# Router logits in two terms and a new order of small TensorE jobs ahead of the first expert

## The edit

The logits' last chunk is the product with the old residual plus the product with `rsb`, the addend; the addition to `hT` waits until TensorE has read the old one (`residual_read`). The last chunk of `u32` is made and turned after the choice. The turn of the residual `(0, 1)` goes ahead of the wait for the choice, `(1, 1)` behind the counting; the totals get a bank and a signal of their own (`tot`); the subtraction `tokens_low(0, 1)` moves behind the one-hot. The filler matmuls are taken out. The first gather runs high and low part of one half, then of the other. The late buffer's load also waits for the squares. Banks are dealt out anew.

```diff
@@ -322,14 +322,15 @@
 
         else:
             pl.add("lg", 3)
+            for t in range(2):
+                pl.add(("ht", t, 0), 4 + 2 * t)
+            pl.add(("ht", 0, 1), 1)
+            pl.add("cum", 3)
+            pl.add("tot", 0)
             pl.add(("ut", 0, 1), 5)
             pl.add(("ut", 1, 1), 7)
-            for t in range(2):
-                pl.add(("ht", t, 0), 4 + 2 * t)
-            pl.add("cum", 3)
-            add("n2ss", bank=2)
-            for t in range(2):
-                pl.add(("ht", t, 1), 5 + 2 * t)
+            pl.add(("ht", 1, 1), 2)
+            add("n2ss", bank=1)
     return pl
 
 
@@ -620,6 +621,7 @@
         top_done = sem("top_done")
         topx = sem("topx")
         nsum_done = sem("nsum_done")
+        residual_read = sem("residual_read")
         sel_done = sem("sel_done")
         flag_done = sem("flag_done")
         tok_hi = sem("tok_hi")
@@ -904,6 +906,7 @@
                     sp.wait_ge(filled, B[1, "wo", (7, 6, 4)[PLACE[n] - RING_PLACE]].ready())
                 elif PLACE[n] == LATE:
                     sp.wait_ge(filled, B["ht", 1, 1].ready())
+                    sp.wait_ge(nsq_done, 4 * KD)
                 elif PLACE[n] == END:
                     sp.wait_ge(out_done, 16)
                 if i == len(ids):
@@ -1461,10 +1464,15 @@
                             chunk(2, m, 0)
 
 
+            def hidden(t, hf):
+
+                take(B["ht", t, hf], acc[:, t, hf * 512:hf * 512 + 512], cols=slice(0, 512))
+
+            hidden(0, 0)
+            hidden(1, 0)
+            hidden(0, 1)
             tokens_high(1)
-            for hf in range(2):
-                for t in range(2):
-                    take(B["ht", t, hf], acc[:, t, hf * 512:hf * 512 + 512], cols=slice(0, 512))
+            hidden(1, 1)
 
             def spread_out(last, g):
 
@@ -1928,9 +1936,11 @@
                     dve.tensor_tensor(rsb[:, c0:T], bank(b, cols=slice(c0, T)), rr[:, c0:T], ALU.mult)\
                        .then_inc(emptied[b.bank], 1)
                     dve.wait_ge(emptied[b.bank], b.before + 1)
+                    if l and m == KD - 1:
+                        dve.wait_ge(residual_read, 1)
                     dve.tensor_tensor(hT[:, m, c0:T], hT[:, m, c0:T], rsb[:, c0:T], ALU.add).then_inc(h_done, 1)
                     dve.wait_ge(h_done, KD * (2 * l + 1) + m + 1)
-                    if l:
+                    if l and m < KD - 1:
                         dve.tensor_scalar(u32[:, m, c0:T], hT[:, m, c0:T], col("norm_ffn_g", l, m), None, ALU.mult)\
                            .then_inc(u_done, 1)
                     if m < SPL:
@@ -2037,15 +2047,20 @@
             dve.wait_ge(sel_done, 1)
             last = con[:, C_LAST:C_LAST + 2].rearrange("p (t o) -> p t o", o=1).to_broadcast([P, 2, NE])
             link(dve.scalar_tensor_tensor(wtok[:, :, :], sel[:, :, 0:NE], 1.0, last, ALU.subtract, ALU.mult))
-            tokens_low(0, 1)
+            dve.tensor_scalar(u32[:, KD - 1, NMETA:T], hT[:, KD - 1, NMETA:T], col("norm_ffn_g", 1, KD - 1), None, ALU.mult)\
+               .then_inc(u_done, 1)
 
             b = B["cum"]
             dve.wait_ge(filled, b.ready())
-            link(dve.tensor_tensor(pos[:, :, 0:NE], ps[:, b.bank, 0:2 * NE].rearrange("p (t e) -> p t e", t=2),
-                                   wtok[:, :, :], ALU.add))
+            dve.tensor_tensor(pos[:, :, 0:NE], ps[:, b.bank, 0:2 * NE].rearrange("p (t e) -> p t e", t=2),
+                              wtok[:, :, :], ALU.add).then_inc(emptied[b.bank], 1)
+            dve.wait_ge(emptied[b.bank], b.before + 1)
             hot(0, 0, pos, TOK * CAPS[0]).then_inc(hot_done, 1)
-            link(dve.tensor_copy(cnt[:, 1, :], ps[:, b.bank, 2 * NE:3 * NE]))
-            dve.engine_nop().then_inc(emptied[b.bank], 1)
+            b = B["tot"]
+            dve.wait_ge(filled, b.ready())
+            dve.tensor_copy(cnt[:, 1, :], ps[:, b.bank, 0:NE]).then_inc(emptied[b.bank], 1)
+            dve.wait_ge(emptied[b.bank], b.before + 1)
+            tokens_low(0, 1)
             b = B[1, "n2ss"]
             dve.wait_ge(filled, b.ready())
             dve.tensor_scalar(rv[:, 3:5], ps[:, b.bank, 0:2], 1.0 / D, EPS, ALU.mult, ALU.add).then_inc(var_done, 1)
@@ -2567,10 +2582,12 @@
                     pe.wait_ge(h_done, KD * (2 * l + 1) + c + 1)
                     for t in range(2):
                         lead, n = TILES[t + 1]
-                        q = pe.matmul(ps[:, b.bank, t * NE:(t + 1) * NE], hT[:, c, lead:lead + n], rw[:, c, :],
-                                      start=(c == 0 and t == 0), stop=(c == KD - 1), skip_group_check=True)
-                    if c == KD - 1:
-                        q.then_inc(filled, 1)
+                        pe.matmul(ps[:, b.bank, t * NE:(t + 1) * NE], hT[:, c, lead:lead + n], rw[:, c, :],
+                                  start=(c == 0 and t == 0), stop=False, skip_group_check=True)
+                    turned_chunk(c)
+
+                def turned_chunk(c):
+
                     pe.wait_ge(u_done, c + 1)
                     for t in range(2):
                         b = B["ut", t, c // 4]
@@ -2580,6 +2597,21 @@
                         q = pe.transpose(ps[:, b.bank, c % 4 * P:c % 4 * P + P], u32[:, c, lead:lead + n], ident)
                         if c % 4 == 3:
                             q.then_inc(filled, 1)
+
+                def last_chosen():
+
+                    b, added = B["lg"], B[1, "wo", KD - 1]
+                    for t in range(2):
+                        lead, n = TILES[t + 1]
+                        q = pe.matmul(ps[:, b.bank, t * NE:(t + 1) * NE], hT[:, KD - 1, lead:lead + n], rw[:, KD - 1, :],
+                                      start=False, stop=False, skip_group_check=True)
+                    q.then_inc(residual_read, 1)
+                    pe.wait_ge(emptied[added.bank], added.before + 1)
+                    for t in range(2):
+                        lead, n = TILES[t + 1]
+                        q = pe.matmul(ps[:, b.bank, t * NE:(t + 1) * NE], rsb[:, lead:lead + n], rw[:, KD - 1, :],
+                                      start=False, stop=True, skip_group_check=True)
+                    q.then_inc(filled, 1)
 
                 pe.wait_ge(rnlo, l + 1)
                 for m in halves:
@@ -2603,7 +2635,7 @@
                     if l and m:
                         chosen(m - 1)
                 if l == 1:
-                    chosen(KD - 1)
+                    last_chosen()
                 else:
                     def group(banks, s, per, i, emp):
                         steps = [(m, range(KD)) for m in range(4)]
@@ -2670,34 +2702,31 @@
                     q = pe.transpose(ps[:, b.bank, c * P:(c + 1) * P], hT[:, 4 * hf + c, lead:lead + n], ident)
                 q.then_inc(filled, 1)
 
-            spare = B[1, "wo", 5]
-
-            def unused(n):
-
-                for _ in range(n):
-                    pe.matmul(ps[:, spare.bank, 0:P], ident, ident, start=True, stop=True, skip_group_check=True)
-
             hidden_state(0, 0)
             hidden_state(1, 0)
+            pe.wait_ge(h_done, 4 * KD)
+            hidden_state(0, 1)
             b = B["cum"]
             fill(pe, b)
-            pe.wait_ge(emptied[spare.bank], spare.before + 1)
-            unused(3)
             pe.wait_ge(sel_done, 1)
             before = con[:, C_LT:C_LT + P]
             every = one[:, :].to_broadcast([P, P])
             pe.matmul(ps[:, b.bank, 0:2 * NE], before, sel[:, :, 0:NE], start=True, stop=False, skip_group_check=True)
-            pe.matmul(ps[:, b.bank, 0:NE], every, sel[:, 1, 0:NE], start=False, stop=True, skip_group_check=True)
+            pe.matmul(ps[:, b.bank, 0:NE], every, sel[:, 1, 0:NE], start=False, stop=True, skip_group_check=True)\
+                .then_inc(filled, 1)
+            b = B["tot"]
+            fill(pe, b)
             for t in range(2):
-                q = pe.matmul(ps[:, b.bank, 2 * NE:3 * NE], every, sel[:, t, 0:NE], start=False, stop=True, skip_group_check=True)
+                q = pe.matmul(ps[:, b.bank, 0:NE], every, sel[:, t, 0:NE], start=not t, stop=t == 1)
             q.then_inc(filled, 1)
+            turned_chunk(KD - 1)
+            hidden_state(1, 1)
 
             tokh = uhi[:, :, :].rearrange("p k t -> p (k t)")
             tokl = ulo[:, :, :].rearrange("p k t -> p (k t)")
 
             b = B[1, "n2ss"]
             fill(pe, b)
-            unused(1)
             pe.wait_ge(nsum_done, KD - 2)
             pe.wait_ge(nsq_done, 4 * KD)
             for t in range(2):
@@ -2705,9 +2734,6 @@
                 for c in (0, KD - 1):
                     q = pe.matmul(ps[:, b.bank, t:t + 1], qT[:, c, lead:lead + n], one[:, :], start=(c == 0), stop=(c == KD - 1))
             q.then_inc(filled, 1)
-            hidden_state(0, 1)
-            unused(2)
-            hidden_state(1, 1)
 
             def gather_first(part, b):
 
@@ -2772,7 +2798,6 @@
```

(1 more changed line is left out.)

## What the kernel has to compute

```python
h = h + mix @ w_out[l]
u = rmsnorm(h, norm_ffn_g[l])
...
logits = (xt @ w_router).astype(jnp.float32)
top_val, top_idx = lax.top_k(logits, TOP_K)
top_w = jax.nn.softmax(top_val, axis=-1)
gates = jnp.sum(jax.nn.one_hot(top_idx, N_EXPERTS, dtype=jnp.float32) * top_w[..., None], axis=1)
...
for e in range(N_EXPERTS):
    h = jax.nn.silu(xt @ w_g[e]) * (xt @ w_u[e])
    out = out + (gates[:, e:e + 1] * h) @ w_d[e]
```

## The kernel as it stood

| | before |
|---|---|
| median of 3 runs | 802.27 us (802.0 to 803.81) |
| the profiled execution's own time | 804.76 us |
| its span in the profile | 802.6 us |
| PE / PEld busy | 777.6 us (97%) / 579.9 us (72%) |
| DVE / ACT / POOL busy | 374.3 (47%) / 295.7 (37%) / 72.4 (9%) |
| DMA moved | 207.43 MB, mean 258 GB/s |
| chain that ended last | PE 81%, DVE 7%, DMA 7%, ACT 2% |

### One profiled run, no edit

The page is one execution under the profiler, slowest core; times in us unless marked ns, Lnnn a source line. Parts: engine busy times, 40 slices in busy tenths (PEclk is TensorE's granted clock), DMA queues, the critical chain, the costliest instruction groups (busy, mean ns, idle before and its releaser), DMA issues.

```text
span 802.6 us, 18218 instructions
## 1 busy us (share of the span) xinstructions
PE 777.6 (97%) x7765; PEld 579.9 (72%) x7765; DVE 374.3 (47%) x730; ACT 295.7 (37%) x592; POOL 72.4 (9%) x96
## 2 busy tenths in 40 slices
PE   7999999999999999999998999999999999999994
PEld 6975789999999999998577995546454545554431
DVE  5588887666666665468787753101110101010110
ACT  6568546554454444354956431010101011010100
POOL 2750020000000000000001310001000100100002
PEclk9999989999999999999998999999999999999998
DMA  9803324565553466845360799899999999999994
GB/s 317 244 3 123 103 60 151 160 195 170 184 182 103 141 170 179 252 154 178 125 229 21 287 352 407 308 428 400 419 411 424 401 422 414 421 405 410 425 422 135
DMA packets 88412, 207.43 MB, mean 258 GB/s; under 512 B 6288, under 2 KB 72592, under 8 KB 76048
## 3 DMA queue, kind: packets, MB, share of 16 engines
q1 hardware_dynamic: 85760, 201.80, 67.2%
q0 software_dynamic: 2000, 3.67, 2.3%
q10 hardware_dynamic: 576, 0.87, 0.3%
HBM read 202.66 MB, written 3.67 MB: 257 GB/s over the span
## 4 chain that ended last, share of the span: by engine, by line
PE 81%; DVE 7%; DMA 7%; ACT 2%; issue 1%; SPq 1%; POOL 0%; ACTq 0%; DVEq 0%; POOLq 0%
PE ps L2742 22%; PE ps L777 12%; PE ps L779 12%; PE ps L778 12%; PE ps L2759 9%; DMA over_v<-in_expert_down_dram 5%; PE ps L2343 2%; DVE ring L1578 2%; PE ps L2464 1%; DMA raw<-in_w_in_dram 1%; PE ps L2784 1%; PE ps L2523 1%; PE ps L2362 1%; SPq L914 1%; PE ps L2403 1%
## 5 line engine op out<-in xcount | busy, mean ns | idle before, releaser
L777 PE MATMUL ps<-uhi,ring 128*128 128x272 f32 (+2 forms) x576 | 169.6, 294 | 1.7 <-DVE ring L1578 1.7
L779 PE MATMUL ps<-uhi,ring 128*128 128x272 f32 (+2 forms) x576 | 166.3, 289 | 0.0
L778 PE MATMUL ps<-ulo,ring 128*128 128x272 f32 (+2 forms) x576 | 165.8, 288 | 0.0
L1578 DVE TENSOR_TENSOR ring<-raw,ring 128x1024 fp32r<-128x1024 f32 (+2 forms) x114 | 133.8, 1184 | 61.2 <-ACT ring L1124 59.4
L1124 ACT ACTIVATE ring<-raw 128x1024 fp32r<-128x1024 f32 (+2 forms) x114 | 114.7, 1018 | 59.9 <-PE ps L779 55.1
L777 PEld LDWEIGHTS ps<-uhi,ring 128*128 128x128 f32 (+1 forms) x576 | 108.6, 188 | 5.2 <-DVE ring L1578 2.4
L778 PEld LDWEIGHTS ps<-ulo,ring 128*128 128x128 f32 (+1 forms) x576 | 108.8, 189 | 0.5
L779 PEld LDWEIGHTS ps<-uhi,ring 128*128 128x128 f32 (+1 forms) x576 | 108.5, 188 | 0.0
L2125 DVE SCALAR_TENSOR_TENSOR sg<-sg,slotg,ps 128x352 f32<-128x352 f32 x20 | 10.5, 577 | 150.8 <-PE ps L2742 150.8
L777 PE MATMUL ps<-ahi,ring 128*128 128x272 f32 x176 | 50.8, 289 | 0.0
L778 PE MATMUL ps<-alo,ring 128*128 128x272 f32 x176 | 50.7, 288 | 0.0
(11 more groups left out here) (367 smaller groups left out, 1282.8 us busy)
## 6 DMA issues: line engine op xcount, KB each, us to landing
spare_slot<-in_expert_gate_dram SPq DMA_DIRECT2D x10, 1408.0 KB, 9.3
extra<-in_expert_up_dram SPq DMA_DIRECT2D x9, 1408.0 KB, 25.3
spare_slot<-in_expert_down_dram SPq DMA_DIRECT2D x8, 1536.0 KB, 22.9
raw<-in_ffn_w_gate_dram SPq DMA_DIRECT2D x11, 1024.0 KB, 5.3
raw<-in_ffn_w_up_dram SPq DMA_DIRECT2D x11, 1024.0 KB, 5.3
raw<-in_expert_up_dram SPq DMA_DIRECT2D x8, 1408.0 KB, 12.3
raw<-in_expert_gate_dram SPq DMA_DIRECT2D x8, 1408.0 KB, 21.6
raw<-in_w_in_dram SPq DMA_DIRECT2D x8, 1024.0 KB, 6.0
```

What stands on the lines that cost most here:

```text
L777: pe.matmul(dst, wh, xh, start=start, stop=False, skip_group_check=True)
L778: pe.matmul(dst, wh, xl, start=False, stop=False, skip_group_check=True)
L779: return pe.matmul(dst, wl, xh, start=False, stop=stop, skip_group_check=True)
L1578: dve.tensor_tensor(placed(1, s, src), src, placed(0, s, src).bitcast(F32), ALU.subtract).then_inc(lo_done, 1)
```

## A guess before measuring

Expert-weight DMA was taken to bound the end, with time won only through earlier idleness. A filled wait of 0.5 plus fillers 1.35, less 0.4 idle, gave experts 1.4 us earlier: 800.8 us expected, between 799.7 and 802.4.

## Timing with the edit

The edit hardly moved the run time (+0.47%).

| | before | after |
|---|---|---|
| median of 8 runs each | 802.37 us (801.6 to 804.32) | 806.6 us (803.86 to 808.75) |
| ratio, 95% interval | | 1.0047 (1.0028 to 1.0065) |
| the profiled execution's own time | 804.76 us | 808.58 us |
| its span | 802.6 us | 806.4 us |
| its mean granted clock | 0.988 | 0.98 |

The account below looks back on a forecast made before the run.

Parts of the forecast that it names:

- Time is won or lost where the DMA engines stand idle before the last loads: Expert weight loads: DMA idles from 500 to 504 us; experts starting X earlier move buffer releases and the tail X earlier.
- The experts start 1.4 us earlier: Start of the first expert on TensorE: 480.78 becomes about 479.35 us, X = 1.4.
- The fillers go, 1.35 us of TensorE's time, and the gather takes 3.51 us as before: Between last output block and experts: removing twelve filler passes saves some 1.35 us; the reordered gather still takes 3.51.
- 0.1 to 0.2 and 0.4: Choice of experts: it comes only 0.1 to 0.2 us earlier; TensorE, first turns done, stands some 0.4 idle.
- Strongest way to the other side: Wait for the choice: without fillers the clock falls to 1.2 GHz, ending near 806.7 us; slower by over 0.2%: 0.07.
- the 5.9 that were doubled: Matmuls following the wait for the choice: 5.9 us of them would double if the clock fell to 1.2 GHz.

## Looking back

### Why the prediction was wrong

The main cause, shown: the unread matmuls that the change took out had kept TensorE's clock up. Without them the granted clock fell to 0.50 (1.2 GHz) for about 10 us, across the first gather (6.55 us in place of 3.51) and the first expert's gate product (16.30 in place of 14.32), 5.02 us together. With those matmuls alone taken out of the kernel before, its time was 1.0048 (1.0028 to 1.0069) of that of the kernel before, against 1.0047 (1.0028 to 1.0065) for the whole change; with all six put back into the changed kernel it was 1.0000 (0.9984 to 1.0015).

- *Time is won or lost where the DMA engines stand idle before the last loads, and such idleness follows TensorE's start of the experts.* Right, and it worked against the change: the load of expert weights that was issued at 503.77 us went out at 508.14, 4.37 later, and the last one 4.17 later, with 37.98 us to land as against 38.37.
- *The experts start 1.4 us earlier.* Up to the gather this nearly held: counted from the router logits of the seventh of eight chunks, the gather began 1.17 us sooner. The choice came 0.10 earlier by the same count, and TensorE then stood 0.40 us idle; 0.1 to 0.2 and 0.4 had been forecast.
- *The fillers go, 1.35 us of TensorE's time, and the gather takes 3.51 us as before.* This is the step that failed. The fillers were counted as time to be saved, and the price of what follows them was left as it was. Their size was about right (1.44 in the chain that ended last), but without them the clock fell: 3.04 us of the loss lie in the gather and 1.98 in the gate product.
- *Strongest way to the other side: the wait for the choice lets the clock fall to its 1.2 GHz level, 806.7 us.* The outcome was 806.6, but any slowing by more than 0.2% had been given a chance of only 7%. The fall to 1.2 GHz was right and its cause was not. With the wait filled by a turn of the residual that is needed anyway, no filler added, the clock fell just the same, and the ratio was 1.0028 (1.0005 to 1.0052). With the six matmuls put back one column wide, which holds TensorE almost as long and leaves no wait, it was 1.0043 (1.0026 to 1.0061). The kernel before itself waited 0.36 us in this stretch with the clock at 1.00. So neither the wait nor the time that the fillers take explains the fall: it was the work that the fillers did. That the price agreed was luck in part. From the count of the chosen experts to the end of the gather the matmuls other than fillers take 6.2 us in the chain of the kernel before, and not the 5.9 that were doubled; what was paid was 5.02, some of it in the gate product behind them.

The Trainium skill, in "TensorE: Matmul & The Clock Gate", Part 1, "What's actually happening", names two states of TensorE's clock, 1.2 and 2.4 GHz, and says that a monitor sets them by how busy the engine has been recently. The traces agree on the levels: in this stretch, half microsecond by half microsecond, the clock reads 1.00 or 0.50 but for the edges. The same page, under "HAM oscillation — how this bites in real kernels", puts a matmul kernel's falls down to gaps in which TensorE waits for DMA. This case differs: the clock fell with a wait of 0.40 us for VectorE and with none, and the profile called the engine busy for 4.00 of 4.00 us while it fell.

What stays open: what the rest of the change is worth with the clock held. In the profiled execution with all six matmuls back the gather began 0.46 us sooner than before, counted from the same logits, but the clock fell for 3.4 us in it, and the gather and the gate product took 1.74 us more than before (4.02 and 15.55 us). Why it fell there at all is open; in the profile of the kernel before it stayed at 1.00 in this stretch. How few fillers are enough is open too: with two in the wait the ratio was 1.0004 (0.9983 to 1.0025), with two behind the count of the chosen experts 1.0023 (0.9998 to 1.0048), which are not told apart. None of the changed kernels held the clock through this stretch in its profile.

### What to carry to other kernels

Matmuls whose results nobody reads may be what holds TensorE's clock: before taking them out, ask what follows behind them, and what it would cost at half the clock (here some 10 us at half clock cost 5). Such a stretch of small matmuls ahead of a big product is a place to look; do not rely on the busy column there, which read 4.00 of 4.00 us at either level here, but count matmuls per window and read the granted clock beside them. When a kernel's time spreads more after a change than before (803.86 to 808.75 here, against 801.6 to 804.32), list the mean clock of every run before looking for another reason.

### What the runs showed of the hardware that was not expected

The clock fell although the profile shows no wait of TensorE ahead of it: with the wait for the choice filled by a turn of the residual, sixteen passes of turns, the count and the sums ran back to back, and the clock went to 0.50 at 476 us, about 1 us after the gather had begun. With the fillers put back one column wide not even the weight loads paused, and it went to 0.50 at 475.5. It came back during dense products, after about 10 us at 0.50 in the profiles of five kernels, and after 3.4 us in the two with two fillers in the wait and with all six put back. And the fall was not the same in every run of one kernel: the changed kernel's mean clock lay between 0.98 and 0.987 over eight runs, that of the one with the turn in the wait between 0.981 and 0.99 over ten. The time went with it: with two fillers behind the count, the four runs at 0.982 took 807.86 to 810.08 us, the six others 802.39 to 804.55.
